# Moving TensorE's mixer steps ahead of the v rows in a fused decoder trunk with gathered experts

**Profiler page.** How to read it: one execution, slowest core, us unless ns; L and a number is a source line. 1 busy time by engine, 2 the same in 40 slices (tenths; PEclk the granted TensorE clock), 3 DMA queues, 4 the chain that set the end, 5 groups by cost and what they waited for, 6 DMA issues and landing times.

```text
span 1638.3 us, 16498 instructions
## 1 busy us (share of the span) xinstructions
PE 1129.3 (69%) x5152; PEld 695.5 (42%) x5152; DVE 1120.8 (68%) x2947; ACT 283.1 (17%) x806; POOL 1059.3 (65%) x1030
## 2 busy tenths in 40 slices
PE   7988677787787468865578657786668745545556
PEld 7976454454454244523235435443326511112222
DVE  2658887675775787865566688685657696767552
ACT  2222112121113111121111201111211311111111
POOL 0006776765765777677765677667776577777772
PEclk9999788898899788987799878998889977777778
DMA  9877999999999999999999999999999999999997
GB/s 359 317 313 290 387 374 410 411 412 410 413 411 412 409 408 409 412 411 408 409 412 413 410 393 381 413 412 409 409 410 411 373 410 409 410 409 409 409 410 302
DMA packets 164245, 647.16 MB, mean 395 GB/s; under 512 B 18624, under 2 KB 18880, under 8 KB 151616
## 3 DMA queue, kind: packets, MB, share of 16 engines
q0 software_dynamic: 147456, 536.94, 82.8%
q1 hardware_dynamic: 16704, 109.17, 16.3%
HBM read 644.99 MB, written 1.05 MB: 394 GB/s over the span
## 4 chain that ended last, share of the span: by engine, by line
DMA 36%; POOL 17%; PE 17%; issue 15%; DVE 13%; ACT 2%; POOLq 0%; DVEq 0%; ACTq 0%; PEldq 0%
DMA v_ring<-in_v,idx_all 20%; DMA u_ring<-in_u,idx_all 12%; PE acc L1521 11%; POOL u_ring L439 8%; POOL v_ring L439 8%; DVE u_ring L915 4%; DMA arena<-in_v,idx_all 3%; PE bank L1279 2%; PE bank L1283 2%; DVE w_ring L915 1%; DVE xn L497 1%; POOL w_ring L439 1%; PE bank L1257 1%; DMA w_ring<-in_u,idx_all 1%; POOL arena L439 1%
## 5 line engine op out<-in xcount | busy, mean ns | idle before, releaser
L1521 PE MATMUL acc<-v_ring,diag 128*64 128x512 f32 x1792 | 564.9, 706 | 354.6 <-ACT diag L1179 226.6
L439 POOL DMA_INDIRECT u_ring<-in_u,idx_all x448 | 457.0, 1020 | 282.4 <-issue 130.5
L439 POOL DMA_INDIRECT v_ring<-in_v,idx_all x448 | 478.3, 1068 | 227.8 <-PE acc L1521 125.6
L915 DVE SCALAR_TENSOR_TENSOR u_ring<-u_ring,xrep 128x1024 f32<-128x1024 f32 x384 | 462.5, 1225 | 209.5 <-DMA u_ring<-in_u,idx_all 198.4
L1521 PEld LDWEIGHTS acc<-v_ring,diag 128*64 128x64 f32 x1792 | 234.4, 160 | 662.1 <-issue 364.9
L1179 ACT ACTIVATE diag<-stack,act_w 128x64 f32<-128x64 f32 x512 | 139.6, 337 | 113.1 <-PE acc L1521 101.2
L1521 PE MATMUL acc<-arena,diag 128*64 128x512 f32 x256 | 84.9, 732 | 83.5 <-DMA arena<-in_v,idx_all 82.4
L1283 PE MATMUL bank<-w_ring,xT 128*128 128x256 f32 x448 | 104.8, 396 | 4.9 <-ACTq L969 4.9
L1279 PEld LDWEIGHTS bank<-xT,w_ring 128*128 128x128 f32 x896 | 102.2, 194 | 6.9 <-issue 6.0
L1279 PE MATMUL bank<-xT,w_ring 128*128 128x128 f32 x896 | 104.0, 278 | 0.7 <-ACTq L969 0.5
L1283 PEld LDWEIGHTS bank<-w_ring,xT 128*128 128x128 f32 x448 | 88.3, 199 | 22.1 <-ACTq L969 6.2
(11 more groups left out here) (173 smaller groups left out, 1142.1 us busy)
## 6 DMA issues: line engine op xcount, KB each, us to landing
w_ring<-in_wall SPq DMA_DIRECT2D x86, 1024.0 KB, 8.5
u_ring<-in_u,idx_all POOLq DMA_INDIRECT x448, 16.7
v_ring<-in_v,idx_all POOLq DMA_INDIRECT x448, 16.8
u_ring<-in_wall SPq DMA_DIRECT2D x4, 1024.0 KB, 9.9
v_ring<-in_wall SPq DMA_DIRECT2D x3, 1024.0 KB, 9.3
arena<-in_wall SPq DMA_DIRECT2D x3, 1024.0 KB, 10.6
gains<-in_gains SPq DMA_DIRECT2D x5, 512.0 KB, 13.2
kept<-in_wall SPq DMA_DIRECT2D x2, 1024.0 KB, 12.5
```

Of the source, the lines that this page charges most:

```text
L439: nc.gpsimd.indirect_dma_start(out=ring[:, r, :], out_offset=None, in_=table, in_offset=bass.IndirectOffsetOnAxis(ap=idx_all[:, at:at + 1] ...
L915: V.scalar_tensor_tensor(out=ring[:, r, :], in0=ring[:, r, :], scalar=1.0, in1=token_rows(phase)[r % PACK], op0=ALU.mult, op1=ALU.mult, ac ...
L1521: ins = M(acc[half(r % PACK), s], diag[:, r, :], ring[:, r, s], start=False, stop=last and q + PACK == RING)
```

**Starting point.**

- median of 3 runs: 1641.56 us (1641.02 to 1641.63)
- the profiled execution: 1640.5 us, span 1638.3 us
- busy: TensorE matmul 69%, VectorE 68%, GpSimd 65%, ScalarE 17%
- DMA share by 40th of the span: 9 8 7 7, then 9 or more throughout
- GB/s by 40th of the span: 359 317 313 290 387 374 410 411 412 410 413 411 412 409 408 409 412 411 408 409 412 413 410 393 381 413 412 409 409 410 411 373 410 409 410 409 409 409 410 302
- HBM read: 645 MB, 537 MB of it gathered expert rows
- chain that ended last: DMA 36%, GpSimd 17%, TensorE 17%, issue 15%, VectorE 13%

**Task.**

```python
def peer(h, norm_g, w_q, sub_keys, u, v):
    ...
    experts = (e1 * N_KEYS + e2).reshape(T, PEER_HEADS * PEER_TOPK)
    gates = jax.nn.softmax(cs, axis=-1).reshape(T, PEER_HEADS * PEER_TOPK)

    def chunk(args):
        xc, ec, gc = args
        uc = jnp.take(u, ec, axis=0)
        z = jnp.einsum('td,ted->te', xc, uc).astype(jnp.float32)
        act = jax.nn.gelu(z) * gc
        vc = jnp.take(v, ec, axis=0)
        return jnp.einsum('te,ted->td', act.astype(vc.dtype), vc)
    ...

def reference(...):
    for layer in range(DEPTH):
        if layer < N_A_LAYERS:
            h = h + hgrn2_mixer(...)
        else:
            h = h + dilated_attention(...)
        h = h + peer(h, ffn_norm[layer], peer_w_q[layer], peer_sub_keys[layer], peer_u[layer], peer_v[layer])
    return h
```

**Patch.** On TensorE alone, the steps listed for a round come ahead of that round's v rows, not behind them (`leads`); the other engines keep their order. ScalarE writes its diagonals into 11 slots in turn in place of 8, and in the last phase into 32 slots, which lie in two rows of `gains`, and it waits for a use of v rows only where a slot held an earlier diagonal. In a phase's first round ScalarE takes the tanh ahead of the copy of the last phase's sum from `acc` to `h`, not behind it.

```diff
--- before.py
+++ after.py
@@ -64,6 +64,7 @@
 LENT_FIRST = W_KV
 PAIRS = TILES * (LEVELS + 2 + NJH)
 SCORED = 5
+DIAGS, LAST_DIAGS = 11, 32
 LENT_OF = (RING // 2, LENT - RING // 2)
 
 
@@ -181,6 +182,7 @@
         idx_all = sb("idx_all", [P, 2 * SLOTS], U32)
         gate_all = sb("gate_all", [P, 2 * SLOTS])
         arena = sb("arena", [P, 12 * D])
+        last_diag = gains[:, 0:2, :].rearrange("p n (r m) -> p (n r) m", m=TOK)
         u_more = w_ring[:, :, :].rearrange("p r (c d) -> p (r c) d", d=D)
         v_more = arena[:, 0:RING * D].rearrange("p (r d) -> p r d", d=D)
 
@@ -235,7 +237,7 @@
         ez = sb("ez", [P, TOPK])
         gz = sb("gz", [P, TOPK])
         act_w = sb("act_w", [P, TOPK])
-        diag = sb("diag", [P, RING, TOK])
+        diag = sb("diag", [P, DIAGS, TOK])
 
         def pb(name, width):
             return ctx.enter_context(nc.psum_tensor(name, [P, width], F32))
@@ -308,6 +310,13 @@
             turn = (n - LAST) // 2
             return (base, base_in, LAST + turn + 1) if (n - LAST) % 2 else (more, more_in, turn + 1)
 
+        def diagonal(row):
+
+            if row < LAST * RING:
+                return diag[:, row % DIAGS, :], max(0, row + 1 - DIAGS)
+            row -= LAST * RING
+            return last_diag[:, row % LAST_DIAGS, :], LAST * RING + row + 1 - LAST_DIAGS if row >= LAST_DIAGS else 0
+
         def u_place(n):
             return place(n, u_ring, u_in, u_more, u_more_in)
 
@@ -329,7 +338,7 @@
         def by_slot(a, heads):
             return a[:, 0:heads, :].rearrange("p n (q s) -> p n q s", s=PACK)
 
-        def run(rows_of, mixer, route):
+        def run(rows_of, mixer, route, leads=False):
 
             def side(phase):
                 yield from mixer(phase)
@@ -342,12 +351,15 @@
                 following = side(phase + 1) if phase + 1 < PHASES else iter(())
                 plan = PLANS[phase]
                 for done, kinds in enumerate(plan):
-                    rows_of(phase, done, done + 1)
+                    if not leads:
+                        rows_of(phase, done, done + 1)
                     for kind in kinds:
                         if kind == "R":
                             next(parts[phase])
                         else:
                             parts[phase + 1] = next(following)
+                    if leads:
+                        rows_of(phase, done, done + 1)
                 if len(plan) < ROUNDS:
                     rows_of(phase, len(plan), ROUNDS - GROUPS)
                     rows_of(phase, ROUNDS - GROUPS, ROUNDS)
@@ -1165,18 +1177,21 @@
 
                         act.wait_ge(u_used, RING + SLOTS * phase)
                         tokens(phase)
+                    act.wait_ge(zi_ready, first + n + 1)
+                    A.activation(ez[:, c], zi[:, c], ACT.Tanh, scale=GELU_SCALE).then_inc(ez_ready, 1)
+                    if phase and lo + n == 0:
                         earlier = PHASE_OF[phase - 1][1]
                         act.wait_ge(acc_done, phase)
                         tick(A.activation(h[:, earlier, 0:512], acc[:, 0:512], ACT.Copy))
                         link(A.activation(h[:, earlier, 512:D], acc[:, 512:D], ACT.Copy))
                         act.sem_inc(acc_read, 1)
-                    act.wait_ge(zi_ready, first + n + 1)
-                    A.activation(ez[:, c], zi[:, c], ACT.Tanh, scale=GELU_SCALE).then_inc(ez_ready, 1)
                     act.wait_ge(act_ready, first + n + 1)
                     for r in range(RING):
 
-                        act.wait_ge(v_used, (first + n) * RING + r + 2)
-                        A.activation(diag[:, r, :], stack[:, :], ACT.Copy,
+                        where, free = diagonal((first + n) * RING + r)
+                        if free:
+                            act.wait_ge(v_used, 1 + RING + free)
+                        A.activation(where, stack[:, :], ACT.Copy,
                                      scale=act_w[:, g * RING + r:g * RING + r + 1]).then_inc(diag_ready, 1)
 
                 for n in range(hi - lo):
@@ -1518,7 +1533,7 @@
                                 if s is halves[0]:
                                     pe.wait_ge(diag_ready, (first + n) * RING + r + 1)
                                     pe.wait_ge(arrived[r], 16 * landed)
-                                ins = M(acc[half(r % PACK), s], diag[:, r, :], ring[:, r, s], start=False,
+                                ins = M(acc[half(r % PACK), s], diagonal((first + n) * RING + r)[0], ring[:, r, s], start=False,
                                         stop=last and q + PACK == RING)
                                 if s is halves[1]:
                                     ins.then_inc(v_used, 1)
@@ -1539,7 +1554,7 @@
                     pe.sem_inc(acc_done, 1)
 
             pe.wait_ge(consts_in, 16 * EARLY)
-            run(gather, mixer, route)
+            run(gather, mixer, route, True)
 
 
 # ---- launch: one core; the host lays out weights and gives constants of the shapes ----
```

**Effect.** The edit cost 5.3% of the run time.

The changed kernel takes 1729.24 us (median of 8 runs, 1726.35 to 1732.91) against 1641.59 us for the kernel before (8 runs, 1640.13 to 1642.19): ratio 1.0534, 95% interval 1.0522 to 1.0545. That is 88 us slower. The profiled execution took 1723.7 us.

The account below looks back on a forecast made before the run. The prediction took transfers at 409 to 413 GB/s to bound the kernel from about 160 us on. Its terms, 6 + 8 + 8 + 6 - 4 = +24 us, cut to +17, gave 1658 us, range 1635 to 1675.

Parts of the forecast that it names:

- some 14 us of dips to win: Whole kernel: stretches near 200, 990 and 1290 us below full transfer rate, with their neighbours, add up to some 14 us.
- a last phase in which 32 diagonals bring nothing: Last phase: transfers already run at 409 GB/s to the end, so its 32 diagonals gain nothing.
- The three openings: First mixer step of phases 0, 1 and 2: late v rows idle the transfers, +6, +8 and +8 us.
- the sum: Whole kernel: 6 + 8 + 8 for the openings, 6 for projections just behind, 4 off: +24 us, cut to +17.
- the dip at 1290 us: Near 1290 us: the dip goes because the next phase's scores come earlier, -4 us.
- the cut from 24 to 17 us: Idle transfer time: weight loads fill some of it, so the total of +24 us becomes +17.
- The strongest rival of the prediction: Leading mixer steps end inside the slack of queued gathers and the dips vanish: 1628 us; faster was given 0.2.

**Why the prediction was right in direction and five times too small.**

**The main cause.** The change is 88 us slower because TensorE now takes the v rows only behind the mixer step, that is, behind its wait for VectorE and its own transposes and projections, so that the gathers run dry. With the order alone put into the old kernel it took 1727.1 us, and with the order alone taken out of the changed kernel 1641.4 us against 1641.0 us before (ratio 0.9999, 0.999 to 1.0009). The chain is: a mixer step on TensorE needs what VectorE makes in the same step; VectorE starts that only after the round's u rows and its own routing; the v rows, though landed and with their diagonals written, stand behind it; their 8 slots come free late; GpSimd issues in one order, so its next v gather blocks the u gathers behind it as well; the queued gathers run out and the transfers stop. At the opening of phase 2 the v rows were 29 us late (16 us of wait, 13 us of TensorE's own work), GpSimd stood still for 20.6 us, and the transfers fell to 277 and 70 GB/s in two windows of 10 us. Lost transfers (what is missing to 410 GB/s in every 10 us window below 395) rose from 19.4 to 104.6 us, and in all eight kernels measured the time less the lost transfers lies between 1619 and 1622 us. With equal bytes that says where the time went; that the order sends it there is shown by the two kernels in which it alone was changed. How the 88 us divide into waits and TensorE's own work is shown only for the openings: with all else behind the v rows they cost 34 us, and 22 us when their projection went behind as well.

The Trainium skill says, in "PSUM — Partial Sum Buffer", section "Engine vs sequencer instructions", that GpSimd's queue is strictly first in, first out and that matmuls start in program order. This case agrees: in the 25.5 us that TensorE waited for the norm it began no matmul of the v rows, though the first diagonals had been written from 1011.0 us on, and GpSimd issued no u gather in its 20.6 us.

**What bounds the kernel.** The prediction said: transfers at 409 to 413 GB/s, with only some 14 us of dips to win, and a last phase in which 32 diagonals bring nothing. All of it held: from 160 us on the kernel before lost 14 us in dips; with the order put back the diagonals and the early tanh together changed nothing (0.9999), and the last phase ran at 409 to 410 GB/s in every kernel until its last 40th. The Trainium skill puts the ceiling of a core's 16 DMA engines at about 435 GB/s ("Perfetto Trace Analysis", section "Roofline"). The traces agree: in those of before and after no 20 us window goes over 417 GB/s.

**The three openings.** The prediction priced the step that opens each mixer with 12 us of idle transfers in place of 4, and +28 us for all three with what follows them. The mechanism was right and the size near: with only these three steps leading the kernel took 1675.8 us, +34. The v rows, expected 30 us late at the opening of phase 2, were 29 us late there in the changed kernel and 28 where only these three steps lead. In the latter, the transfers lost at the three openings rose by 12.1, 15.9 and 10.6 us, where the prediction had 8, 10 and 10.

**The step that failed** is the sum: it held the three openings and put the other 35 steps at nothing, with no reason given. They make 54 of the 88 us. The prediction counted a wait for VectorE's same step at a mixer's opening; the source shows five more steps with a long one (attention's second norm and its q norm and rotation, twice, and the norm of HGRN2's outputs), and all five also have TensorE work between the wait and the v rows. In the changed kernel they held the v rows back by 18 to 30 us each, against 29 at the openings. With all eight leading the kernel took 1693.8 us, so the five make some 19 us. The other 30 steps cost 17 us by themselves (1658.1 us); which part of it comes from TensorE's own work and which from shorter waits was not separated. And the two sets add 18 us to each other: 53 + 17 = 70, measured 88. At attention's q step of phase 1 the v rows were 18.2 us late both in the changed kernel and where only the eight lead, but 9.2 us of transfers were lost in the one and 6.9 in the other. That a late round leaves less in the queue for the next one would explain it, but this was not tested.

**The deductions.** One term went the wrong way. The prediction took 4 us off for the dip at 1290 us, which was to go. It had lost 3.5 us, and in its place the changed kernel has two, at 1325 and 1370 us, that lost 6 us. The other, the cut from 24 to 17 us as weight loads were to fill idle time, was right in kind: two loads of 1 MB fell into the gap at the openings of phases 1 and 2, worth about 3 us each, and none at that of phase 0. With the opening's projection, which frees the weight slots, put behind the v rows, TensorE took them 10 us earlier at the opening of phase 2 and only 2.6 us came back there. But the cut was taken from a count that was far too small.

**The strongest rival of the prediction**, that the leading steps end within the slack of the queued gathers and the time falls to 1628 us, is out: at the openings the wait alone exceeds the slack. With only the three openings leading and their projection put behind the v rows, these still came 17.9 us late at the opening of phase 2, and the kernel took 1664.0 us, 22 us over the one before.

**What to carry to other kernels.**

When work moves ahead of other work on an in-order engine, go through every step that moves, not only the largest, and add its waits (by the last engine that releases them) and its own work: that is how late the things behind it become. A step that waits for its partner's same step belongs behind work that is ready. Where transfers bound the kernel, sum the windows in which they run below their rate: here that sum placed the added time of every run to within 3 us, step by step, when no busy share did. It does not say what stopped them. And where the buffers are refilled in one fixed order by one engine, the first slot that comes free late stops all refills behind it.

**What the runs showed of the hardware.**

Gathers that restart into an empty queue do not come to full rate at once. The clearest case is the opening of phase 0 in the changed kernel, where no weight load runs beside them and GpSimd issues one gather each 1.24 us from 199.5 us on, which would be 422 GB/s for 512 KB:

```profile
201.00:203.00 2.00, 2.00 (x12) 0.61 (x10) 1.93 (x13) 0.86 (x3) 1.65 (x2) 1.00 0.82 256
203.00:205.00 2.00, 2.00 (x10) 0.52 (x6) 1.50 (x8) 0.08 (x1) 1.44 (x2) 1.00 0.93 272
205.00:207.00 2.00, 1.04 (x5) 0.36 (x5) 0.00 (x0) 0.00 (x0) 1.39 (x3) 1.00 0.94 285
207.00:209.00 2.00, 1.53 (x5) 0.33 (x3) 0.00 (x0) 0.00 (x0) 1.70 (x2) 1.00 0.87 291
209.00:211.00 2.00, 1.78 (x7) 0.50 (x6) 0.00 (x0) 0.00 (x0) 1.39 (x3) 1.00 1.04 422
```

So a dry queue costs more than the gap itself, here 8 us at about two thirds of the rate. A gather's median time from issue to landing fell from 16.8 to 7.9 us for `v_ring` in the changed kernel, while the kernel became slower; this fits fewer gathers queued ahead of each. And while TensorE waited at an opening, its granted clock was 0.50 (1.2 GHz). Where the v rows followed such a wait almost directly, with the opening's projection put behind them, a matmul took up to 1116 ns against a median of 592 in the same 32, and at the opening of phase 2 it took 3.8 us from the first of them until GpSimd could issue. Where the projection had gone ahead and the granted clock was back at 1.00 (2.4 GHz), it took 2.2 us and the longest was 644 ns.
